# Moving TensorE's buffers to multiples of 2048 bytes in a float32r encoder trunk

### What does this kernel compute?

```python
for layer in range(2):
    if layer % 2 == 0:   # recurrent branch and spatial gating, one output projection
        x = x + rglru_sgu_mixer(rms_norm(x, norm_ab[e]), w_in_ab[e], ..., w_out_ab[e])
    else:                # 16 heads of 64, own chunk of 64 and the 8 before it
        x = x + chunk_band_attention(rms_norm(x, norm_attn[o]), w_qkv[o], rel_bias[o], w_o[o])
    x = x + conv_ffn(rms_norm(x, norm_ffn[layer]), ffn_w_up[layer], ..., ffn_w_down[layer])
return rms_norm(x, norm_final)

def conv_ffn(h, w_up, conv_w, conv_b, w_down):      # d_ff = 2752
    z = causal_dwconv(h @ w_up, conv_w, conv_b)
    g, u = jnp.split(z, 2, axis=-1)
    return (jax.nn.silu(g) * u) @ w_down
```

### What does the change do?

Addresses of the persistent buffers.

The order in which persistent buffers are allocated changes, and two unused buffers, pad and pad2, fill up to the next multiple of 2048 bytes. No instruction changes. The first buffer begins at byte 16512 of a partition before and after.

```diff
+ROW = 2048
...
+        par = persistent("par", [P, N_PARAMS], F32)
+        persistent("pad", [P, -(-nc.sbuf_base // ROW) * ROW // 4 - nc.sbuf_base // 4], F32)
         x = persistent("x", [P, KT, T], F32)
         xh = persistent("xh", [P, KT, T], F32R)
         xl = persistent("xl", [P, KT, T], F32R)
         raw = persistent("raw", [P, RAW, UNIT], F32)
         wh = persistent("wh", [P, RING, KT, P], F32R)
         wl = persistent("wl", [P, RING, KT, P], F32R)
-        par = persistent("par", [P, N_PARAMS], F32)
-        ident = persistent("ident", [P, P], F32)
         rstd = persistent("rstd", [P, T], F32)
...
         bn6 = persistent("bn6", [P, 4, 6], F32)
+        ident = persistent("ident", [P, P], F32)
+        persistent("pad2", [P, -(-nc.sbuf_base // ROW) * ROW // 4 - nc.sbuf_base // 4], F32)
```

### Where does the old version spend its time?

How to read it: one execution, slowest core, us unless ns; L and a number is a source line. 1 busy time by engine, 2 the same in 40 slices (tenths; PEclk the granted TensorE clock), 3 DMA queues, 4 the chain that set the end, 5 groups by cost and what they waited for, 6 DMA issues and landing times.

```text
span 1133.1 us, 15509 instructions
## 1 busy us (share of the span) xinstructions
PE 1112.2 (98%) x5199; PEld 918.1 (81%) x5199; DVE 650.0 (57%) x1062; ACT 435.8 (38%) x672; POOL 535.1 (47%) x417
## 2 busy tenths in 40 slices
PE   8999999999999999999999999999999999999996
PEld 6787888888888888887888888788888888888885
DVE  4776466766666632223777777666766666641103
ACT  6683433322323223323555555543223222232321
POOL 5567754444444445553332323363544444445542
PEclk9999999999999999999999999999999999999998
DMA  9263322322232233323322222132223222232302
GB/s 312 73 213 118 104 102 75 111 93 93 96 106 94 93 96 108 111 93 112 103 83 94 74 93 75 56 112 94 93 93 104 99 93 93 95 109 94 110 19 74
DMA packets 37875, 115.07 MB, mean 102 GB/s; under 512 B 4912, under 2 KB 7600, under 8 KB 37840
## 3 DMA queue, kind: packets, MB, share of 16 engines
q1 hardware_dynamic: 35520, 110.39, 29.2%
q10 hardware_dynamic: 2320, 4.21, 1.2%
HBM read 112.19 MB, written 6.59 MB: 105 GB/s over the span
## 4 chain that ended last, share of the span: by engine, by line
PE 39%; issue 32%; POOL 23%; DVE 3%; ACT 2%; DMA 0%; POOLq 0%; DVEq 0%; SPq 0%; ACTq 0%
PE bank L1218 13%; PE bank L1219 13%; PE bank L1220 13%; POOL wl L368 12%; POOL wl L367 10%; POOL mxl L392 0%; DVE x L1211 0%; ACT wh L463 0%; DMA x<-x_in 0%; ACT L496 0%; DVE bank L912 0%; DVE axc L913 0%; DVE bank L911 0%; POOLq L365 0%; ACT decay L592 0%
## 5 line engine op out<-in xcount | busy, mean ns | idle before, releaser
L367 POOL TENSOR_TENSOR wl<-raw,wh 128x512 fp32r<-128x512 f32 x190 | 249.3, 1312 | 562.0 <-ACT wh L463 561.9
L1218 PE MATMUL bank<-xh,wh 128*128 128x512 f32 x976 | 383.3, 393 | 1.9 <-DVE xl L838 1.8
L1220 PE MATMUL bank<-xh,wl 128*128 128x512 f32 x976 | 380.3, 390 | 0.0
L1219 PE MATMUL bank<-xl,wh 128*128 128x512 f32 x976 | 380.1, 389 | 0.0
L463 ACT ACTIVATE wh<-raw 128x1024 fp32r<-128x1024 f32 x190 | 201.1, 1059 | 370.8 <-PE bank L1220 326.5
L368 POOL TENSOR_TENSOR wl<-raw,wh 128x512 fp32r<-128x512 f32 x190 | 259.2, 1364 | 0.0
L1218 PEld LDWEIGHTS bank<-xh,wh 128*128 128x128 f32 x976 | 183.4, 188 | 41.9 <-DVE xl L838 2.0
L1220 PEld LDWEIGHTS bank<-xh,wl 128*128 128x128 f32 x976 | 183.3, 188 | 38.5
L1219 PEld LDWEIGHTS bank<-xl,wh 128*128 128x128 f32 x976 | 183.4, 188 | 37.1
L1218 PE MATMUL bank<-ah,wh 128*128 128x512 f32 (+1 forms) x357 | 136.3, 382 | 0.0
L1220 PE MATMUL bank<-ah,wl 128*128 128x512 f32 (+1 forms) x357 | 136.2, 381 | 0.0
(11 more groups left out here) (199 smaller groups left out, 1172.5 us busy)
## 6 DMA issues: line engine op xcount, KB each, us to landing
raw<-weights SPq DMA_DIRECT2D x190, 512.0 KB, 3.3
bias_scratch<-ext_scratch SPq DMA_DIRECT2D x1, 4096.0 KB, 19.2
bias<-bias_scratch ACTq DMA_DIRECT2D x8, 512.0 KB, 3.7
x<-x_in SPq DMA_DIRECT2D x8, 256.0 KB, 5.7
out<-x SPq DMA_DIRECT2D x4, 384.0 KB, 2.9
raw<-weights SPq DMA_DIRECT2D x4, 256.0 KB, 5.1
out<-x SPq DMA_DIRECT2D x2, 256.0 KB, 2.1
lng<-ln_g SPq DMA_DIRECT2D x1, 256.0 KB, 8.6
```

What stands on the lines that cost most here:

```text
L367: nc.gpsimd.tensor_tensor(low[:, 0:FIRST], raw[:, c % RAW, 0:FIRST], high[:, 0:FIRST], ALU.subtract)
L1218: nc.tensor.matmul(dst, w_hi_part, m_hi, start=first, stop=False)
L1219: nc.tensor.matmul(dst, w_hi_part, m_lo, start=False, stop=False)
L1220: return nc.tensor.matmul(dst, w_lo_part, m_hi, start=False, stop=last)
```

### What were the times without the change?

| | before |
|---|---|
| time, median (lowest to highest) | 1134.74 us (1133.98 to 1134.89) |
| the profiled execution: its time, its span | 1134.91 us, 1133.1 us |
| TensorE matmuls busy | 1112.2 us, 98% |
| TensorE weight loads busy | 918.1 us, 81% |
| VectorE / ScalarE / GpSimd busy | 650.0 / 435.8 / 535.1 us |
| granted TensorE clock, mean | 0.992 |

### What was predicted before the run?

The prediction took TensorE to bound the kernel; 9.5 us from the down and output projections and 0.9 us from scores and weighted values made 10.4 us, so 1134.7 - 10.4 = 1124.3 us, between 1115 and 1132.

### Did it help?

Run time went down by 0.8%.

| | before | after |
|---|---|---|
| time, median of 4 runs (lowest to highest) | 1134.82 us (1133.98 to 1135.98) | 1125.74 us (1125.33 to 1126.48) |
| ratio, 95% interval | | 0.992 (0.9903 to 0.9937) |
| the profiled execution: its span | 1133.1 us | 1123.4 us |
| granted TensorE clock, mean | 0.992 | 0.994 |

The kernel is 9.1 us faster; the spans of the two profiled executions differ by 9.7 us.

A forecast was written before the change was run, and what follows sets the result against it.

The forecast's parts named there:

- TensorE bounds the kernel, and its start-to-start distance is the price: Whole kernel: TensorE is busy 98% of the span without gaps, so the distance between two matmul starts counts.
- A moving stream that starts off a multiple of 64 or 128 bytes pays 6.7 ns: Down and output projections: 1424 matmuls of 512 columns (or two halves) each lose 6.7 ns, 9.5 us together.
- the surplus belongs to the moving stream and not to the weight load: Products on xh and ah: 544 against 560 cycles for 512 columns, laid to the moving operand's address; weight load the same.
- The surplus grows with the columns: Second down projection: 560 cycles for 512 columns and 280 for 256, so the excess was taken as proportional to columns.
- 0.9 us from the matmuls of the scores and the weighted values: Attention: about 17 matmuls per head pair, 8 pairs, each 6.7 ns shorter, 0.9 us together.
- Nothing on the 2928 matmuls on xh and xl: Products streaming xh and xl: they already have the short distance of 0.2267 us, so no gain expected.
- the two alternatives: All matmuls gain up to 58 us further (one chance in ten), or xh and xl slow down, about 1154 us (slower: 0.08).
- The 58 us that the remaining 32 cycles above 512 might have given: All 4352 matmuls: the remaining 32 cycles also hang on the start, up to 58 us further; one chance in ten.
- the way to a slower result: xh and xl: the short distance belongs to offset 128, so offset 0 adds 19.6 us, about 1154 us; slower 0.08.
- The sum: Whole kernel: the whole 10.4 us reaches the end, 1134.7 - 10.4 = 1124.3 us.

### Why was the prediction right in its time and wrong in its reason?

- **Main cause, as measured.** The kernel went from 1134.82 to 1125.74 us because the matmuls of the two down projections (moving operands ah, al) and of the two output projections (yh, yl and oh, ol) each start 16 cycles sooner after the one before, 0.2267 instead of 0.2333 us for 512 columns. Their moving buffers now lie a multiple of 2048 bytes from the weights' buffers wh and wl, where they lay 672 - 128 = 544 bytes off. It is that distance and not alignment: with everything moved by the same 32 bytes, so that no such buffer began on a multiple of 64, the kernel still took 1126.68 us; with only the weights' buffers moved by 32 bytes it took 1151.77 us, 26 us more than the changed kernel's 1125.74 us. Nor is it the other engines' work on the same buffers: in the down projections of the kernel before, the matmuls during which ScalarE or GpSimd was writing wh or wl took 560 cycles on average, and so did those during which neither was; after the change both kinds took 544.

- **TensorE bounds the kernel, and its start-to-start distance is the price.** Right: with a granted clock of 1.00 from 118 us on and no gaps, what was taken off the matmuls came off the time. The first output projection, the first down projection, the attention's output projection and the whole tiles of the second down projection gained 1.2, 3.5, 1.0 and 3.0 us, where 192, 520, 192 and 455 matmuls times 6.7 ns give 1.3, 3.5, 1.3 and 3.0 us.

- **A moving stream that starts off a multiple of 64 or 128 bytes pays 6.7 ns.** Wrong, although it forecast the right matmuls of 512 columns. The case before could not tell a start from a distance, since the weights' buffers lay 128 bytes behind a multiple of 2048 for both kinds of product. It failed where the argument said that the surplus belongs to the moving stream and not to the weight load: shifting the weight buffers alone by 32 bytes put the same 16 cycles on the products with xh as on those with ah. That the time came out was luck in this step: the change also moved the weights' buffers to a multiple of 2048. Had they been 32 bytes off it, the same reasoning would have given 1126.4 us, and 1151.77 us was measured. The Trainium skill, in "TensorE: Matmul & The Clock Gate", section "Step-by-step: what each phase is for", describes two independent read ports of TensorE, one for the streamed operand and one for the weights. No run here shows the ports; what the runs show is that the two streams are not independent in their rate, as the relative position of their buffers changes it by 3% (544 to 560 cycles).

- **The surplus grows with the columns.** Wrong as a general statement. At 544 bytes it was 48 cycles for 512 columns and 24 for 256; at distance zero it is 32 for both (0.2267 and 0.1200 us). The forecast took 0.4 us off the last tile, which is done in halves; it became 0.3 us longer (16.45 to 16.79 us).

- **0.9 us from the matmuls of the scores and the weighted values.** The term missed: the whole stretch from the first scores to the last output projection's start went from 171.1 to 170.7 us. The distance would explain it, though no run took this stretch alone, so this is argued and not shown: there both operands come from the same group of buffers (kh and kl with qh and ql, pth and ptl with vv), which moved together, so their distance was a multiple of 2048 before as well.

- **Nothing on the 2928 matmuls on xh and xl.** Right; both up projections kept their length (236.0 and 236.0 us, 236.1 and 236.0 us), because xh and wh were a multiple of 2048 apart before, too. Neither of the two alternatives came about. The 58 us that the remaining 32 cycles above 512 might have given did not come: at distance 0 the matmuls took 544 cycles whether the buffers began 128, 0 or 32 bytes behind a multiple of 2048. Nor did the way to a slower result, that offset 0 might be as dear as 672; but 32 bytes between xh and wh do cost what it named: with xh and xl alone moved by 32 bytes the kernel took 1145.26 us, 19.5 us more.

- **The sum.** The two missed terms are worth 0.8 us (halves) and 0.6 us (attention), and the attention's output projection 0.2 us (1.28 us forecast, 1.05 us measured). Start and end of the kernel gave 0.9 us that was not forecast and that no run ties to the change: the start alone varied between 117.4 and 120.0 us over six kernels that hardly differ in it. So the misses partly cancelled. In the spans 9.7 us stand against 10.4 us forecast, in the medians (1134.8 and 1125.7 us) 9.1 us.

What stays open: the rates per distance are measured, but what in the memory or in TensorE makes them is not, and it is not explained why 64 bytes cost 5 cycles and 128 bytes 16. Nor was it told apart whether the weights that matter are those in use or those loaded meanwhile, as both lie in wh and wl. Distances that differ by a multiple of 512 were not told apart, since the weight tiles of a unit themselves lie 512 bytes apart.

### What carries over to other kernels?

Where float32r matmuls follow one another without gaps, read the distance between their starts, stage by stage, before looking at anything else: two stages of the same shape with different distances (0.2267 and 0.2333 us here) can differ by nothing but where their buffers lie. For matmuls of 512 columns put the moving operand's buffer a multiple of 2048 bytes from that of the weights; a common shift of all by 32 bytes did no harm, and 64, 96 or 128 bytes were not enough. For 256 columns this placing was not the best, as the table below shows. A small buffer allocated between two large ones cost 0.7% to 2.3% of this kernel (8.4 us with the stage buffers 32 bytes off, 26.0 us with the weights), and an unused pad takes that away.

### What did the runs show of the hardware?

Cycles of 2.4 GHz from start to start (granted clock 1.00), products of 128x128 float32r weights, each matmul with a weight load of its own:

| moving minus weights' buffer, bytes | modulo 512 | 512 columns | 256 columns | seen with |
|---|---|---|---|---|
| 0 | 0 | 544 | 288 | xh in five kernels; ah, yh, oh after; everything moved by 32 |
| 32, 544 | 32 | 560 | 280 | ah, yh, oh before; xh, ah, yh, oh moved by 32 |
| 64, 576 | 64 | 549 to 550 | 283 | yh at 64; ah, yh, oh at 576 |
| 96 | 96 | 560 | not measured | oh at 96 |
| 128 | 128 | 560 | 284 | ah at 128 |
| -32 | 480 | 560 | 284 | weights alone moved by 32 |

None of these reaches 512 cycles. The Trainium skill, in "TensorE: Matmul & The Clock Gate", section "Back-to-back issue gap", has 518 cycles for 512 columns at full clock, as the gap of isolated matmuls. The shortest steady distance measured here, on float32r with a weight load under each matmul, is 544, and the measurement decides for this kernel.

That the surplus at distance 0 is 32 cycles whether 256 or 512 columns stream, and at distance 32 is half as large for half the columns, was not expected: for 256 columns the best placing for 512 is the dearest of those measured. The column for 256 rests on one output tile of one stage, with ah and al as the moving operand.
